# The last output chunk of a decoder step, taken by token halves

**Profiler page.** One profiled execution on the slowest core, in us unless ns is written; L12 is line 12 of the kernel. 1 busy time (PEld: TensorE's weight loads), 2 busy tenths in 40 slices (PEclk: granted clock), 3 DMA queues, 4 the chain that ended last, 5 costly groups with the idle time before them and its releaser, 6 DMA issues.

```text
span 1166.5 us, 20736 instructions
## 1 busy us (share of the span) xinstructions
PE 1121.4 (96%) x8518; PEld 1036.9 (89%) x8518; DVE 443.7 (38%) x625; ACT 372.7 (32%) x497; POOL 470.0 (40%) x265
## 2 busy tenths in 40 slices
PE   6999999999999999899899999999999999999996
PEld 5998999999999988765454599999999999999996
DVE  5847742011211230656672644452332333201142
ACT  6213343232211234245534423342322223221221
POOL 5332545565533414215611134343435343434540
PEclk9999999999999999999999999999999999999998
DMA  8325332323632223542127682323232323222211
GB/s 261 122 72 173 97 89 75 109 68 113 200 108 73 72 77 115 163 137 55 20 56 215 179 306 73 109 73 109 72 108 72 108 75 105 81 91 99 92 54 74
DMA packets 109317, 126.86 MB, mean 109 GB/s; under 512 B 10494, under 2 KB 102806, under 8 KB 107727
## 3 DMA queue, kind: packets, MB, share of 16 engines
q1 hardware_dynamic: 105448, 119.66, 33.0%
q10 hardware_dynamic: 3815, 6.44, 1.7%
HBM read 111.90 MB, written 16.17 MB: 110 GB/s over the span
## 4 chain that ended last, share of the span: by engine, by line
PE 78%; issue 12%; POOL 5%; DVE 3%; ACT 1%; DMA 1%; POOLq 0%; ACTq 0%; DVEq 0%
PE D L1845 57%; PE E L1845 6%; PE D L2084 5%; POOL w_lo L736 5%; PE D L2069 1%; PE D L2070 1%; DVE nmax L1536 1%; PE E L2048 1%; PE E L2140 1%; PE E L2017 1%; PE E L2043 0%; PE E L2100 0%; DVE obuf L1560 0%; PE E L2205 0%; DMA qmx<-th 0%
## 5 line engine op out<-in xcount | busy, mean ns | idle before, releaser
L736 POOL TENSOR_TENSOR w_lo<-w_raw,w_hi 128x1024 fp32r<-128x1024 f32 x164 | 405.2, 2493 | 542.0 <-ACT w_hi L828 522.0
L828 ACT ACTIVATE w_hi<-w_raw 128x1024 fp32r<-128x1024 f32 x164 | 164.2, 1050 | 282.6 <-PE D L1845 239.8
L1845 PE MATMUL D<-hH,w_hi 128*128 128x260 f32 x1152 | 238.8, 289 | 4.5 <-DVE cb L1290 3.2
L1845 PE MATMUL D<-hH,w_lo 128*128 128x260 f32 x1152 | 233.1, 284 | 0.0
L1845 PE MATMUL D<-hL,w_hi 128*128 128x260 f32 x1152 | 232.7, 284 | 0.0
L1845 PEld LDWEIGHTS D<-hH,w_hi 128*128 128x128 f32 x1152 | 179.1, 190 | 9.6 <-issue 5.0
L1845 PEld LDWEIGHTS D<-hH,w_lo 128*128 128x128 f32 x1152 | 178.7, 190 | 0.0
L1845 PEld LDWEIGHTS D<-hL,w_hi 128*128 128x128 f32 x1152 | 178.3, 189 | 0.0
L1845 PE MATMUL D<-onH,w_lo 128*128 128x260 f32 x816 | 164.5, 283 | 0.0
L1845 PE MATMUL D<-onH,w_hi 128*128 128x260 f32 x816 | 164.4, 282 | 0.0
L1845 PE MATMUL D<-onL,w_hi 128*128 128x260 f32 x816 | 164.2, 283 | 0.0
(11 more groups left out here) (375 smaller groups left out, 1456.3 us busy)
## 6 DMA issues: line engine op xcount, KB each, us to landing
w_raw<-in_w_in SPq DMA_DIRECT2D x64, 512.0 KB, 5.0
w_raw<-in_w_ffn_in SPq DMA_DIRECT2D x44, 512.0 KB, 4.4
slot<-in_cache_kv SPq DMA_DIRECT2D x64, 128.0 KB, 2.5
w_raw<-in_w_ffn_out SPq DMA_DIRECT2D x16, 512.0 KB, 3.9
rows_b<-rnorm_d SPq DMA_DIRECT2D x8, 512.0 KB, 5.0
w_raw<-in_w_nsa_out SPq DMA_DIRECT2D x8, 512.0 KB, 6.8
win<-in_cache_win SPq DMA_DIRECT2D x4, 1024.0 KB, 9.2
w_raw<-in_w_o SPq DMA_DIRECT2D x8, 512.0 KB, 4.1
```

The source lines that it names most:

```text
L736: nc.gpsimd.tensor_tensor(wl[b][:, x], raw[b][:, x], wh[b][:, x].bitcast(F32), ALU.subtract)\
L828: nc.scalar.activation(wh[b][:, x], raw[b][:, x], ACT.Copy).then_inc(hi_done, 1)
L1845: ins = mm(out2[:, a, 0:HALF], lhsT, rhs[:, a * HALF:(a + 1) * HALF], start=first, stop=last)
```

**Timings so far.**

| what | value |
|---|---|
| median of three runs | 1171.38 us (1169.79 to 1171.51) |
| the profiled execution, its own time | 1168.23 us |
| its span in the profile | 1166.5 us |
| TensorE matmul busy | 1121.4 us (96%) |
| VectorE busy | 443.7 us (38%) |
| ScalarE busy | 372.7 us (32%) |
| GpSimd busy | 470.0 us (40%) |
| DMA traffic over the span | 126.86 MB, mean 109 GB/s |

**Computes.**

```python
def _rmsnorm(x, g):
    xf = x.astype(jnp.float32)
    y = xf * lax.rsqrt(jnp.mean(xf * xf, axis=-1, keepdims=True) + EPS)
    return (y * g.astype(jnp.float32)).astype(x.dtype)

def _swiglu(h, w_in, w_out):
    gt, up = jnp.split(h @ w_in, 2, axis=-1)
    return (jax.nn.silu(gt) * up) @ w_out
...
        xp = xp + _swiglu(_rmsnorm(xp, norm2_g[l]), w_ffn_in[l], w_ffn_out[l])
...
    y_prompt = _rmsnorm(xp, final_g)
    y_sample = _rmsnorm(xs, final_g)
```

**Modification.** The last chunk's products are ordered by token half first: both feature tiles for tokens 0 to 259, then both for tokens 260 to 519. Residual sum, squares, transposes, norm weight, token sums, root, reciprocal, scaling and stores are done for token tiles 0 and 1 and then for 2, 3 and the samples. The squares of tiles 6 and 7 are no longer added into `rstd` by VectorE; TensorE accumulates `rstd`, the squares of tile 6 and the squares of tile 7 in three matmul calls for each token group instead of two. The sums go to other places in PSUM.

```diff
--- before.py
+++ after.py
@@ -294,6 +294,8 @@
         o_all = tmp[:, 0, 0:KVC].rearrange("p (g d) -> p g d", g=N_KV)
         o_own = tmp[:, 1, 0:2 * DH]
         rms_y, rstd_y = smalls[:, 1, 0:QT + 1], smalls[:, 2, 0:QT + 1]
+        token_mean = E[:, :, 0:2].rearrange("p (a b) x -> p a b x", b=2)[:, :, 0, :]
+        own_mean = D[1][0:NS, 0, 256:257]
 
 
         x_landed = [sem(f"x_landed{q}") for q in range(QT)]
@@ -1101,23 +1103,31 @@
             for c in range(C_FO, C_END):
                 if c < C_END - 2:
                     hi((c + 2) // 2, c % 2)
-                if c % 3 == (C_FO + 2) % 3:
+                if c % 3 == (C_FO + 2) % 3 and c < C_END - 1:
                     for m in range(2):
                         n = (c - C_FO) // 3 * 2 + m
                         act.wait_ge(x_last, 4 + n + 1)
                         square(2, n)
                 if c == C_FO:
                     nc.scalar.activation(smalls[:, 3, 0:1], eps_col[:, :], ACT.Sqrt)
-            act.wait_ge(sq_summed, 2)
-            nc.scalar.activation(rms_y[:, 0:QT], E[:, :, 0:1].squeeze(2), ACT.Sqrt, bias=eps_col[:, 0:1]).then_inc(rms_done, 1)
-            nc.scalar.activation(rms_y[0:NS, QT:QT + 1], D[0][0:NS, 0, 0:1], ACT.Sqrt, bias=eps_col[0:NS, 0:1])\
-                .then_inc(rms_done, 1)
-            act.wait_ge(y_ready, 1)
-            act.wait_ge(y_weighed, KT)
-            for n, q in enumerate((1, 3)):
+            act.wait_ge(sq_added, KT + 6)
+            for a in range(2):
+                x = slice(a * HALF, (a + 1) * HALF)
+                for m in range(2):
+                    act.wait_ge(x_last, 10 + 2 * a + m + 1)
+                    nc.scalar.activation(tmp[:, m, x], xT[:, 6 + m, x], ACT.Square).then_inc(sq_done, 1)
+                act.wait_ge(sq_summed, 2 + a)
+                nc.scalar.activation(rms_y[:, 2 * a:2 * a + 2].unsqueeze(2), token_mean[:, :, a:a + 1], ACT.Sqrt,
+                                     bias=eps_col[:, 0:1]).then_inc(rms_done, 1)
+                if a == 1:
+                    nc.scalar.activation(rms_y[0:NS, QT:QT + 1], own_mean, ACT.Sqrt, bias=eps_col[0:NS, 0:1])\
+                        .then_inc(rms_done, 1)
+                act.wait_ge(y_ready, a + 1)
+                act.wait_ge(y_weighed, 8 + 2 * a)
+                q = 2 * a + 1
                 nc.scalar.activation(y_tok[:, q, :], y_tok[:, q, :], ACT.Copy, scale=rstd_y[:, q:q + 1])\
                     .then_inc(y_scaled_a, 1)
-                act.wait_ge(y_scaled_a, n + 1)
+                act.wait_ge(y_scaled_a, a + 1)
                 act.dma_start(y_prompt[0, q * P:(q + 1) * P, :], y_tok[:, q, :]).then_inc(out_written, 16)
 
 
@@ -1819,16 +1829,27 @@
             dve.wait_ge(g_landed, 64)
             for n in range(6):
                 weigh(n)
-            last_tile(6)
-            add_square(2, 6, 0)
-            weigh(6)
-            last_tile(7)
-            weigh(7)
-            dve.wait_ge(rms_done, 3)
-            nc.vector.reciprocal(rstd_y, rms_y).then_inc(y_ready, 1)
-            dve.wait_ge(y_ready, 1)
-            dve.wait_ge(y_weighed, KT)
-            for q in (0, 2):
+            for a in range(2):
+                x = slice(a * HALF, (a + 1) * HALF)
+                for m in range(2):
+                    dve.wait_ge(pe_done, 2 * (C_END - 1) + 2 * a + m + 1)
+                    nc.vector.scalar_tensor_tensor(xT[:, 6 + m, x], E[:, 2 * m + a, 0:HALF], 0.5, xT[:, 6 + m, x],
+                                                   ALU.mult, ALU.add).then_inc(x_last, 1)
+                for m in range(2):
+                    dve.wait_ge(y_turned, 6 + 2 * a + m + 1)
+                    x, q = slice((6 + m) * P, (7 + m) * P), slice(2 * a, 2 * a + 2)
+                    ins = nc.vector.tensor_tensor(y_tok[:, q, x],
+                                                  D[0][:, m, 256 * a:256 * a + 256].rearrange("p (q x) -> p q x", q=2),
+                                                  g_row[:, x].unsqueeze(1).to_broadcast([P, 2, P]), ALU.mult)
+                    if a == 1:
+                        ins = nc.vector.tensor_tensor(ys_tok[:, x], D[1][0:NS, m, 0:P], g_row[0:NS, x], ALU.mult)
+                    ins.then_inc(y_weighed, 1)
+                n = slice(2 * a, 2 * a + 2 + a)
+                dve.wait_ge(rms_done, 2 + 2 * a)
+                nc.vector.reciprocal(rstd_y[:, n], rms_y[:, n]).then_inc(y_ready, 1)
+                dve.wait_ge(y_ready, a + 1)
+                dve.wait_ge(y_weighed, 8 + 2 * a)
+                q = 2 * a
                 nc.vector.tensor_scalar(y_tok[:, q, :], y_tok[:, q, :], rstd_y[:, q:q + 1], None, ALU.mult)\
                     .then_inc(y_scaled_v, 1)
             nc.vector.tensor_scalar(ys_tok[:, :], ys_tok[:, :], rstd_y[0:NS, QT:QT + 1], None, ALU.mult)\
@@ -2319,28 +2340,66 @@
                         turn_y(k // 2)
                     if (j, m) == (4, 0) and k % 4 == 0:
                         turn_y(4 + k // 4)
-                    if (j, m, k) == (5, 1, 3):
-                        turn_y(6)
                 return between
+
+            def turn_half(a, m):
+                n = 6 + m
+                pe.wait_ge(x_last, 10 + 2 * a + m + 1)
+                pe.wait_ge(y_weighed, 5 + 2 * a + m)
+                for q in (2 * a, 2 * a + 1):
+                    ins = turn(D[0][:, m, q * P:(q + 1) * P], xT[:, n, q * P:(q + 1) * P], ident[:, :])
+                if a == 1:
+                    ins = turn(D[1][0:NS, m, 0:P], xT[:, n, SEQ:T], ident[:, :])
+                ins.then_inc(y_turned, 1)
+
+            def token_sums(sq, q, first, last):
+                out, w = (token_mean[:, q % 2, q // 2:q // 2 + 1], slice(q * P, (q + 1) * P)) if q < QT \
+                    else (own_mean, slice(SEQ, T))
+                return mm(out, sq[:, w], ones[:, 0:1], start=first, stop=last)
+
+            def last_half(a):
+                for m in range(2):
+                    for k in range(FT - 2 * KT):
+                        if a == 0 and m == 0 and k == 0:
+                            pe.wait_ge(lo_done, 2 * (C_END - 1) + 1)
+                        if a == 0 and m == 0 and k == KT // 2:
+                            pe.wait_ge(lo_done, 2 * (C_END - 1) + 2)
+                        w, x = slice(k * CW + m * P, k * CW + (m + 1) * P), slice(a * HALF, (a + 1) * HALF)
+                        o = E[:, 2 * m + a, 0:HALF]
+                        mm(o, wh[1][:, w], actH[1][:, KT + k, x], start=False, stop=False)
+                        mm(o, wh[1][:, w], actL[1][:, KT + k, x], start=False, stop=False)
+                        ins = mm(o, wl[1][:, w], actH[1][:, KT + k, x], start=False, stop=(k == FT - 2 * KT - 1))
+                        if k == FT - 2 * KT - 1:
+                            ins.then_inc(pe_done, 1)
+                        if (a, m) == (1, 0) and k in (1, 3):
+                            turn_half(0, k // 2)
+                        if (a, m, k) == (1, 1, 0):
+                            for q in range(2):
+                                token_sums(rstd, q, True, False)
+                                pe.wait_ge(sq_done, 16)
+                                token_sums(tmp[:, 0, :], q, False, False)
+                                ins = token_sums(tmp[:, 1, :], q, False, True)
+                            ins.then_inc(sq_summed, 1)
 
             for j in range(6):
                 output_chunk(0, j)
-            for j in range(6):
+            for j in range(5):
                 output_chunk(1, j, turns_within(j))
-
-            def token_sums(sq, qs, first):
-                for q in qs:
-                    out, w = (E[:, q, 0:1], slice(q * P, (q + 1) * P)) if q < QT else (D[0][0:NS, 0, 0:1], slice(SEQ, T))
-                    ins = mm(out, sq[:, w], ones[:, 0:1], start=first, stop=not first)
-                return ins
-
-            pe.wait_ge(sq_added, 2 * KT - 1)
-            token_sums(rstd, (0, 1), True)
-            turn_y(7)
-            pe.wait_ge(y_weighed, KT - 1)
-            token_sums(rstd, (2, 3, 4), True)
-            pe.wait_ge(sq_done, 2 * KT)
-            token_sums(tmp[:, 1, :], range(QT + 1), False).then_inc(sq_summed, 1)
+            pe.wait_ge(sq_added, KT + 6)
+            for a in range(2):
+                last_half(a)
+            turn_half(1, 0)
+            pe.wait_ge(sq_done, 17)
+            pe.wait_ge(rms_done, 2)
+            pe.wait_ge(y_weighed, 9)
+            for q in (2, 3, 4):
+                token_sums(rstd, q, True, False)
+                token_sums(tmp[:, 0, :], q, False, False)
+            turn_half(1, 1)
+            pe.wait_ge(sq_done, 18)
+            for q in (2, 3, 4):
+                ins = token_sums(tmp[:, 1, :], q, False, True)
+            ins.then_inc(sq_summed, 1)
 
 
 _INS = ["x_prompt", "x_sample", "cache_kv", "cache_win", "state_sconv", "state_lru_conv", "state_lru_h", "page_table",
```

**Effect.** About level: a run takes 0.16% less time than it did.

Timed side by side in 20 runs each, the changed kernel took 1167.3 us in the median (1165.3 to 1170.93) and the kernel before 1169.72 us; the ratio is 0.9984, with a 95% interval of 0.9976 to 0.9992, or 1.9 us less (0.9 to 2.8 us). One of the 20 runs of before, at 1377.74 us, was disturbed and is not in the ratio. In a second series beside the kernel before (11 runs of the changed one), the ratio was 0.9995 (0.9986 to 1.0004).

The account below looks back on a forecast made before the run. Bound by TensorE's gapless products, then a 12.3 us serial tail ending in store transfers. Sums +1.2 us and queue +0.5 us, but last issue only 0.35 us later and 2.8 us of transfer: 1.0 us saved, 1170.4 us (1168.6 to 1172.0).

Parts of the forecast that it names:

- The end is bound by the bytes, not by the last issue: Final stores: DMA engines full near 400 GB/s; 1.08 MB instead of 2.13 MB behind the last issue, taking 2.8 us.
- The added token sums cost 1.2 us on the path: TensorE: 15 token sums instead of 10, two 0.12 us matmuls each, 1.2 us more, nearly all ahead of the last scaling.
- ScalarE's queue holds the second half's sums by 0.5 us: ScalarE scales and issues its first store before squaring the second half, so that half's sums wait some 0.5 us.
- The saving: End of the kernel: transfers end at 1164.2 us in place of 1165.2 us, 1.0 us saved.
- The time: Whole kernel: 1170.4 us, 8 times in 10 between 1168.6 and 1172.0 us.
- The slower side: Second half waits behind first half's scaling on VectorE and ScalarE 3 us more, ending 1172.5 us; over 0.2% slower: chance 0.08.

**Why the prediction had the source of the gain right and the time wrong.**

The main cause of the measured gain: the kernel before ended on the transfer of the whole of `y_prompt` and `y_sample`, 2.13 MB at 330 to 400 GB/s, of which the greater part moved behind its last computation. The change sends 1.05 MB of it out under the last products and sums. With those two stores held back until the second half was scaled, and nothing else altered, the stretch from a common mark in chunk 80 to the end took 31.62 us and not 28.90 us: 2.7 us for the early departure. Without it the split into halves is a loss of 1.3 us against the 30.31 us of before. The net is 1.4 us.

- **The end is bound by the bytes, not by the last issue.** The prediction said so from DMA engines that were full near 400 GB/s, and it held. With the two stores left out of the kernel before, its last store was issued 0.56 us earlier but it ended 1.90 us earlier. In the changed kernel the last block moved 1.08 MB in some 3.1 us; the prediction had 2.8 us.
- **The added token sums cost 1.2 us on the path.** The size held: the last product moved from 17.96 to 19.18 us behind the mark, and taking 8 of the sum matmuls out of the changed kernel gave 0.96 us back, 0.12 us each. The count behind it was another. The prediction took the 10 added matmuls; in the traces 12 sum matmuls went in ahead of the last product, and one transpose of the samples moved behind it.
- **ScalarE's queue holds the second half's sums by 0.5 us.** This step failed, and it is the term of the sum that was mis-sized. The prediction let ScalarE scale and issue a store (1.15 and 0.35 us) ahead of the second squares, and set the last square root 1.9 us later than before. (Its terms, 1.2 and 0.5 us, make 1.7 us; it does not say where the other 0.2 us come from.) It came 22.48 us behind the mark in place of 21.12 us, 1.36 us later. The queue was there, but it lay beside the path: with the two early stores left out ScalarE began the second squares 0.4 us earlier, and the sums began at the same 20.30 us behind the mark. What released them by the trace was VectorE's weighing (multiplying by the norm's weight) of the sample rows, which lie in the same part of PSUM, `D[1][:, 0]`, as the samples' sum; the code waits for `y_weighed` there, and the prediction did not have that wait. No run took it away. Nor did it credit that residual sums, squares and transposes behind the last product are of half size (0.43 us in place of 0.70 us for the residual sum). With both, the chain from the last product to the last root grew by 0.14 us only, 3.30 against 3.16 us, where the prediction had 0.5 us and the 0.2 us unaccounted for. So the last store went out 0.25 us earlier than before, where the prediction had it 0.35 us later.
- **The saving.** Predicted 1.0 us; the traces show 1.41 and 1.44 us in two executions of the changed kernel. 0.25 us of it is the earlier last store, and 1.16 us the shorter stretch behind that store's issue, 4.60 us in place of 5.76 us, where the prediction had 1.35 us: its error there, 0.2 us, went the other way. Timed, it was 1.9 us (0.9 to 2.8) in 20 runs and 0.6 us (-0.5 to 1.6) in a second series of 11. Both intervals hold 1.4 us.
- **The time.** Predicted 1170.4 us with a lower end of 1168.6 us; measured 1167.3 us. The mechanism has 0.4 us of that miss. Another 1.7 us are the starting point: the prediction subtracted from 1171.38 us, the median of three runs, and in 20 runs the kernel before has 1169.72 us. The remaining 1.0 us is the difference between the step of the two medians (2.4 us) and the 1.4 us that the traces show; runs of either kernel spread over 5 us, and I put it down to that. The range was drawn too narrow for a starting point known from three runs.
- **The slower side.** Predicted as a second half that waits 3 us longer in line: nothing of the kind was seen. The kernel that did come out slower, by 1.3 us in the trace, was the one with the same computation and no early stores, for the sums' price.

**What to carry to other kernels.**

Where a kernel ends on a block of stores with the DMA engines full, count the bytes that are still to move behind the last computation: here the 1.05 MB that left early were worth 2.7 us, and that paid for work that by itself made the kernel 1.3 us slower. Price such work in full where it is put between products that run without a gap (here 0.12 us a matmul), and look for the wait that comes last, one for a shared PSUM buffer for instance, before a queue on another engine is charged. When the effect is a thousandth of the time, compare traces from a common mark near the change; spans and medians of few runs move more than the effect does.

**What the runs showed of the hardware.**

The mark in chunk 80 was reached between 1136.19 us and 1139.79 us in eight executions, and the two ends of that range belong to the kernel before and to a version that differs only in its last stores. Behind the mark, two executions of the changed kernel agreed to 0.03 us. A part of the movement is TensorE's clock. In four of the eight executions the granted clock from 660 to 670 us was 0.83, part of the time at the lower of its two levels (1.2 GHz), and in the other four it was 1.00; the mark came at 1138.03 to 1139.79 us in the first four and at 1136.19 to 1138.28 us in the others. The changed kernel is in both groups. TensorE was busy for 3.9 to 4.3 us of the 5 us before that stretch in all eight, so that busy time does not tell the groups apart.

A run's time is not its span alone. In the kernel before and in the two versions that keep its computation in place (two stores left out, products by halves only) the time is 1.67 to 1.80 us longer than the span of the same run. In the changed kernel it is 1.69 to 2.82 us longer (1.92 and 2.03 us in the medians of two series), and with its early stores left out 1.77 to 2.71 us. What lies in that time no trace shows, but a difference of times holds it and a difference of traces does not.

From the last data to the end of the span there is a further time without data: in windows of 0.1 us the last data move 0.8 to 1.1 us before the end of the span in all eight executions (in the changed kernel 1165.5 and 1166.6 us). The Trainium skill, in "DMA: Bandwidth & Descriptors", section "Anatomy of one DMA — SWDGE (gpsimd) path", puts most of a transfer's fixed cost of about 2 us into waiting for the last byte's receipt; these stores come from other queues than the ones that section measures, but the traces agree in kind, with 0.8 to 1.1 us. No run here splits that time further.

With all four stores behind the last scaling, the rate was 385 to 410 GB/s over 4 us on end. The same page of the Trainium skill, section "Where 436 GB/s comes from", says that for traffic between HBM and SBUF the HBM side binds at about 358 GB/s for a core, a half of what it gives for a stack of two cores. With one core at work the measured rate was above that, and the measurement decides.
